# Building the expert gates from three bf16 one-hot products instead of one float32 product

**Profiler page.** One profiled execution on the slowest core, in us unless ns is written; L12 is line 12 of the kernel. 1 busy time (PEld: TensorE's weight loads), 2 busy tenths in 40 slices (PEclk: granted clock), 3 DMA queues, 4 the chain that ended last, 5 costly groups with the idle time before them and its releaser, 6 DMA issues.

```text
span 2643.4 us, 42738 instructions
## 1 busy us (share of the span) xinstructions
PE 2606.3 (99%) x14610; PEld 2247.4 (85%) x14610; DVE 1694.6 (64%) x3143; ACT 1484.6 (56%) x2552; POOL 641.0 (24%) x350
## 2 busy tenths in 40 slices
PE   8999999999999999999999999999999999999998
PEld 7789999998888887789999997888888887878887
DVE  4568757885555565459567875555567756555774
ACT  4445578875445454454578875454455545554553
POOL 0007877760000000018877740000001000001000
PEclk9999999999999999999999999999999999999999
DMA  6245544446555554345544446555556555534564
GB/s 221 88 160 175 183 160 144 144 144 205 195 193 191 193 171 141 108 158 178 182 155 142 143 155 206 191 192 194 193 169 202 188 194 168 167 109 162 167 190 153
DMA packets 124320, 447.51 MB, mean 169 GB/s; under 512 B 14312, under 2 KB 14952, under 8 KB 123936
## 3 DMA queue, kind: packets, MB, share of 16 engines
q1 hardware_dynamic: 120096, 434.16, 50.3%
q0 software_dynamic: 2608, 9.08, 1.2%
q10 hardware_dynamic: 1488, 2.59, 0.3%
HBM read 444.74 MB, written 1.05 MB: 169 GB/s over the span
## 4 chain that ended last, share of the span: by engine, by line
PE 94%; DVE 2%; ACT 2%; issue 1%; DMA 0%; ACTq 0%; POOL 0%; DVEq 0%
PE ps L824 42%; PE ps L780 19%; PE ps L785 10%; PE ps L1042 4%; PE ps L796 4%; PE ps L802 4%; PE ps L799 4%; PE ps L1113 1%; PE ps L1013 1%; PE ps L1059 1%; PE ps L731 0%; PE ps L885 0%; ACT w_hi L420 0%; DVE stats L1938 0%; PE ps L1228 0%
## 5 line engine op out<-in xcount | busy, mean ns | idle before, releaser
L420 ACT CAST w_hi<-ring 128x1024 fp32r<-128x1024 f32 (+1 forms) x812 | 851.6, 1049 | 822.0 <-PE ps L824 524.3
L432 DVE TENSOR_TENSOR w_lo<-ring,w_hi 128x1024 fp32r<-128x1024 f32 (+1 forms) x633 | 772.9, 1221 | 555.5 <-ACT w_hi L420 545.9
L432 POOL TENSOR_TENSOR w_lo<-ring,w_hi 128x1024 fp32r<-128x1024 f32 (+1 forms) x179 | 429.4, 2399 | 1595.8 <-ACT w_hi L420 1397.3
L824 PE MATMUL ps<-w_hi,x_parts 128*128 128x512 f32 x2976 | 745.1, 391 | 2.9 <-ACT w_hi L420 1.4
L824 PEld LDWEIGHTS ps<-w_hi,x_parts 128*128 128x128 f32 x2976 | 554.3, 188 | 123.6 <-issue 6.4
L780 PE MATMUL ps<-x_parts,w_hi 128*128 128x512 f32 x2208 | 564.4, 397 | 0.1
L780 PEld LDWEIGHTS ps<-x_parts,w_hi 128*128 128x128 f32 x2208 | 396.2, 189 | 71.2 <-ACT w_hi L420 0.3
L824 PE MATMUL ps<-w_lo,x_parts 128*128 128x512 f32 x1488 | 402.7, 389 | 0.3 <-DVE w_lo L432 0.3
L824 PEld LDWEIGHTS ps<-w_lo,x_parts 128*128 128x128 f32 x1488 | 278.2, 188 | 59.4 <-DVE w_lo L432 1.7
L785 PEld LDWEIGHTS ps<-x_parts,w_lo 128*128 128x128 f32 x2208 | 300.9, 190 | 22.8
L785 PE MATMUL ps<-x_parts,w_lo 128*128 128x256 f32 x2208 | 307.5, 282 | 0.0
(11 more groups left out here) (285 smaller groups left out, 2324.4 us busy)
## 6 DMA issues: line engine op xcount, KB each, us to landing
ring<-in_u SPq DMA_DIRECT2D x256, 512.0 KB, 3.3
ring<-in_v SPq DMA_DIRECT2D x256, 512.0 KB, 4.2
ring<-in_ffn_in SPq DMA_DIRECT2D x88, 512.0 KB, 3.6
ring<-in_ffn_out SPq DMA_DIRECT2D x44, 512.0 KB, 3.7
ring<-in_wq SPq DMA_DIRECT2D x32, 512.0 KB, 3.3
ring<-in_ple_gate SPq DMA_DIRECT2D x16, 512.0 KB, 3.3
SC<-in_rows POOLq DMA_DIRECT2D x11, 512.0 KB, 4.9
ring<-in_a_qk SPq DMA_DIRECT2D x8, 512.0 KB, 4.5
```

Source lines behind the costliest of these rows:

```text
L420: nc.scalar.copy(part(w_hi, i)[:, used(name)], tile(i)[:, used(name)]).then_inc(tiles_hi, 1)
L432: eng.tensor_tensor(part(w_lo, i)[:, at], tile(i)[:, at], part(w_hi, i)[:, at], ALU.subtract).then_inc(tiles_low[LOW[n][0]], 1)
L824: mm = nc.tensor.matmul(acc[:, 2 * tb + f, 0:cnt], x[:, k + c, tb * P:(tb + 1) * P], part(w, i)[:, at:at + cnt], start=(first and n == 0 a ...
```

**Starting point.**

| What | us |
|---|---|
| Time, median of 3 runs | 2644.06 (2643.52 to 2646.43) |
| Span of the profiled execution | 2643.4 |
| PE / DVE / ACT / POOL busy over the span | 2606.3 / 1694.6 / 1484.6 / 641.0 |
| PE busy in each of the windows of 40 or 50 us between 350 and 600, and between 1300 and 1600 | all of it |
| DVE / ACT / POOL busy in 480 to 520, in the stretch of the groups | 32.73 / 33.74 / 28.42 of 40 |
| PE products of the groups (L1042), 1024 instructions, two for each float32 product | 135.2 in sum |
| Start of the hi products of two tiles in a row without a group | 602.74 and 605.53 |
| Granted TensorE clock in all these windows | 1.00 |
| GpSimd remainder of one tile, mean (L432) | 2.40 |
| DVE product or comparison of 128x512 values (L1815, L2202) in 360 to 583, mean | 0.68 and 0.69 |
| Last step of the routing on DVE, and transposes of `routes` on PE (PE's end wakes DVE), second layer | 1297.58 and 1328.78 |

**Reference program.**

```python
s1, i1 = lax.top_k(s[:, :, 0], K)                      # K = 16, 8 heads, 128 keys each
s2, i2 = lax.top_k(s[:, :, 1], K)
cand_s = (s1[..., :, None] + s2[..., None, :]).reshape(T, PEER_HEADS, K * K)
cand_i = (i1[..., :, None] * PEER_N_KEYS + i2[..., None, :]).reshape(T, PEER_HEADS, K * K)
top_s, top_pos = lax.top_k(cand_s, K)
expert_idx = jnp.take_along_axis(cand_i, top_pos, axis=-1)
gates = jax.nn.softmax(top_s, axis=-1)
...
ub = jnp.take(u, eb, axis=0)
act = jax.nn.gelu(jnp.einsum('thkd,td->thk', ub, xb), approximate=False)
vb = jnp.take(v, eb, axis=0)
return jnp.einsum('thk,thkd->td', gb * act, vb)
```

**Change tried.** The one-hot matrices become bf16, and the gate is split into three bf16 pieces whose sum is the gate. VectorE writes both one-hot matrices of a group in one comparison (128x1024) and multiplies the tile matrix by two of the pieces (two 128x512 products); ScalarE multiplies by the third (four 128x128 products). The comparison before that was a subtraction on GpSimd, an absolute value and a clipped ramp on ScalarE, is gone. TensorE adds three bf16 products for each token where it had one float32 product. GpSimd takes the remainder of every tile of `u`; before, VectorE took every second one in the stretch of the groups. The groups now begin at tile 45 and follow four of five tiles, to tile 123.

```diff
@@ -65,9 +65,10 @@
 EXPERT_TILES = 128
 GROUP = 4
 GROUPS = T // GROUP
-LOOPED_U = 48
-FIRST_GROUP = 52
-EXPS_AT = 40
+PIECES = 3
+LOOPED_U = 40
+ROUTES_AT = 42
+FIRST_GROUP = 45
 RET_H = 4
 
 
@@ -138,13 +139,26 @@
             (f"ple_proj{layer}", 4)]
 
 
+def after(n):
+
+    return FIRST_GROUP + (5 * n) // 4
+
+
+GROUP_AT = {after(n): n for n in range(GROUPS)}
+
+
+def groups_before(j):
+
+    return sum(after(n) < j for n in range(GROUPS))
+
+
 def u_slot(layer, j):
 
-    return SLOT[f"u{layer}"] + j + min(max(j - FIRST_GROUP, 0), GROUPS)
+    return SLOT[f"u{layer}"] + j + groups_before(j)
 
 
 def group_slot(layer, n):
-    return u_slot(layer, FIRST_GROUP + n) + 1
+    return u_slot(layer, after(n)) + 1
 
 
 def tiles_with_gates(layer, j):
@@ -154,7 +168,7 @@
 
 def gated_before(j):
 
-    return GROUP * min(max(j - FIRST_GROUP, 0), GROUPS)
+    return GROUP * groups_before(j)
 
 
 def turn(name):
@@ -191,7 +205,7 @@
 
     if name in TURNED_STAGES:
         return j == 0
-    return name in ("u0", "u1") and (j < FIRST_GROUP or (j < FIRST_GROUP + GROUPS and j % 2 == 1))
+    return name in ("u0", "u1")
 
 
 def low_counts():
@@ -271,12 +285,13 @@
             return ps[:, 4 + s % 4, :]
 
         rows = SC[:, 2 * 1024:4 * 1024].rearrange("p (r n) -> p r n", r=2)
-        gated_rows = shaped(SC[:, 0:1024], 2, GROUP, P)
-        place = shaped(SC[:, 1024:2048], 2, GROUP, P)
-        distance = shaped(SC[:, 2048:3072], 2, GROUP, P)
+        gated_rows = shaped(SC[:, 512:2048].bitcast(BF16), 2, PIECES, GROUP, P)
+        one_hots = shaped(SC[:, 2048:3072].bitcast(BF16), 2, 2, GROUP, P)
+        gate_low = SC[:, 3584:3584 + T]
+        gate_rest = SC[:, 0:T]
+        rounded = SC[:, T:2 * T].bitcast(BF16).rearrange("p (k t) -> p k t", k=2)
         gelus = shaped(SC[:, 3072:3584], 2, T)
         routes = ps[:, 0:2, :]
-        slots = SC[:, 3584:3584 + T]
 
         def gelu_of(j):
 
...
@@ -629,7 +642,7 @@
 
             def load_p(layer):
 
-                moved(pool, group_slot(layer, GROUPS - 1))
+                pool.wait_ge(gate_rows, 2 * (GROUPS * layer + 1))
                 pool.dma_start(pT, a[f"p{layer}"]).then_inc(p_in, 16)
 
             def experts(layer):
@@ -643,19 +656,8 @@
                 for j in range(LOOPED_U, EXPERT_TILES):
                     if low_on_pool(name, j):
                         take_low(pool, name, j)
-                    if j == FIRST_GROUP + GROUPS:
+                    if j == EXPERT_TILES - 8:
                         load_p(layer)
-                    n = j - FIRST_GROUP + 2
-                    if n == 0:
-                        pool.wait_ge(routes_turned, layer + 1)
-                    if 0 <= n < GROUPS:
-
-                        if n >= 2:
-                            pool.wait_ge(place_rows, GROUPS * layer + n - 1)
-                        of = slots[:, GROUP * n:GROUP * n + GROUP]
-                        nc.gpsimd.tensor_tensor(distance[:, n % 2], iota[:, None, :].to_broadcast([P, GROUP, P]),
-                                                of[:, :, None].to_broadcast([P, GROUP, P]), ALU.subtract
-                                                ).then_inc(distances, 1)
 
             def scale_first(name):
 
@@ -1020,7 +1022,7 @@
                 with pe.Fori(0, LOOPED_U // BODY, 1) as turns:
                     for j in range(BODY):
                         split_tall(f"u{layer}", j, u_slot(layer, j), turns)
-                for j in range(LOOPED_U, LOOPED_U + 2):
+                for j in range(LOOPED_U, ROUTES_AT):
                     split_tall(f"u{layer}", j, u_slot(layer, j))
 
                 pe.wait_ge(routes_ready, layer + 1)
@@ -1036,17 +1038,20 @@
 
                     s = group_slot(layer, n)
                     slot_free(pe, s)
-                    pe.wait_ge(gate_rows, GROUPS * layer + n + 1)
-                    pe.wait_ge(place_rows, GROUPS * layer + n + 1)
+                    pe.wait_ge(gate_rows, 2 * (GROUPS * layer + n + 1))
+                    pe.wait_ge(one_hots_ready, GROUPS * layer + n + 1)
+                    pe.wait_ge(gate_low_rows, GROUPS * layer + n + 1)
                     for t in range(GROUP):
-                        mm = nc.tensor.matmul(bank(s)[:, t * P:(t + 1) * P], place[:, n % 2, t],
-                                              gated_rows[:, n % 2, t], start=True, stop=True)
+                        for piece in range(PIECES):
+                            mm = nc.tensor.matmul(bank(s)[:, t * P:(t + 1) * P], one_hots[:, n % 2, 1, t],
+                                                  gated_rows[:, n % 2, piece, t],
+                                                  start=(piece == 0), stop=(piece == PIECES - 1))
                     full(mm, s)
 
-                for j in range(LOOPED_U + 2, EXPERT_TILES):
+                for j in range(ROUTES_AT, EXPERT_TILES):
                     (split_twin if j >= FIRST_GROUP else split_tall)(f"u{layer}", j, u_slot(layer, j))
-                    if 0 <= j - FIRST_GROUP < GROUPS:
-                        gate_group(j - FIRST_GROUP)
+                    if j in GROUP_AT:
+                        gate_group(GROUP_AT[j])
 
                 pe.wait_ge(p_in, 16 * (layer + 1))
                 for c in range(2):
@@ -1523,47 +1528,41 @@
 
                     s = group_slot(layer, n)
                     slot_here(act, s)
-                    tiles = slice(FIRST_GROUP + n + 1, EXPERT_TILES)
+                    tiles = slice(after(n) + 1, EXPERT_TILES)
                     S.copy(expert_tokens[:, GROUP * n:GROUP * n + GROUP, tiles].rearrange("p t e -> p e t"),
                            bank(s).rearrange("p (t e) -> p e t", t=GROUP)[:, tiles, :]).then_inc(gates_kept, 1)
 
-                def distances_of(n):
-
-                    act.wait_ge(distances, GROUPS * layer + n + 1)
-                    S.activation(distance[:, n % 2], distance[:, n % 2], ACT.Abs).then_inc(distances_abs, 1)
-
-                def places(n):
-
-                    act.wait_ge(distances_abs, GROUPS * layer + n + 1)
+                def low_rows(n):
+
+                    act.wait_ge(one_hots_ready, GROUPS * layer + n + 1)
                     if n >= 2:
                         slot_here(act, group_slot(layer, n - 2))
-                    S.activation(place[:, n % 2], distance[:, n % 2], ACT.Relu, scale=-1.0, bias=1.0
-                                 ).then_inc(place_rows, 1)
+                    for t in range(GROUP):
+                        at = GROUP * n + t
+                        ins = S.mul(gated_rows[:, n % 2, 2, t], one_hots[:, n % 2, 0, t], gate_low[:, at:at + 1])
+                    ins.then_inc(gate_low_rows, 1)
 
                 for j in range(2, BODY):
                     take_high(act, f"u{layer}", j)
                     experts(j - 2)
-                with act.Fori(1, EXPS_AT // BODY, 1) as turns:
+                with act.Fori(1, LOOPED_U // BODY, 1) as turns:
                     for j in range(BODY):
                         take_high(act, f"u{layer}", j, turns)
                         experts(j - 2, turns)
                 act.wait_ge(softmax_wanted, layer + 1)
                 S.activation(FV[:], FV[:], ACT.Exp).then_inc(softmax_exps, 1)
-                for j in range(EXPS_AT, EXPERT_TILES):
+                for j in range(LOOPED_U, EXPERT_TILES):
                     take_high(act, f"u{layer}", j)
                     if j - 2 < FIRST_GROUP:
                         experts(j - 2)
                     else:
                         second_of(j - 2)
-                    n = j - FIRST_GROUP
-                    if 0 <= n < GROUPS:
-                        places(n)
+                    if j in GROUP_AT:
+                        low_rows(GROUP_AT[j])
                     if j - 2 >= FIRST_GROUP:
                         experts_with_gates(j - 2)
-                    if 0 <= n - 2 < GROUPS:
-                        keep_gates(n - 2)
-                    if 0 <= n + 1 < GROUPS:
-                        distances_of(n + 1)
+                    if j - 2 in GROUP_AT:
+                        keep_gates(GROUP_AT[j - 2])
                 take_high(act, f"v{layer}", 0)
                 for j in range(EXPERT_TILES - 2, EXPERT_TILES):
                     second_of(j)
@@ -2188,25 +2187,38 @@
                 routing(layer)
                 gates_from_exps(layer)
                 dve.wait_ge(routes_here, layer + 1)
-                V.tensor_copy(slots, routes[:, 0, T:2 * T]).then_inc(routes_turned, 1)
+                gates = routes[:, 1, 0:T]
+                step(V.tensor_copy(rounded[:, 0], gates))
+                wait()
+                tt(gate_rest, gates, rounded[:, 0], ALU.subtract)
+                wait()
+                step(V.tensor_copy(rounded[:, 1], gate_rest))
+                wait()
+                tt(gate_low, gate_rest, rounded[:, 1], ALU.subtract)
+                step(V.tensor_copy(routes[:, 1, :], rounded.rearrange("p k t -> p (k t)")))
+                wait()
 
```

(35 more changed lines are left out.)

**Outcome.** Slower: a run takes 2.3% more time than it did.

The changed kernel takes 2707.16 us (median of 4 runs, 2705.75 to 2707.94) against 2643.8 us on the same chip: a ratio of 1.0229 (95% interval 1.0217 to 1.0242), 63.4 us more. It is slower, and the time lies in the forecast range.

A forecast was written before the change was run, and what follows sets the result against it. TensorE bounds before, VectorE's turn with its wait for ScalarE after: plus 47 to 57 us per layer, less some 5 for groups made ahead, gives plus 84 to 104 us. Predicted 2732 us, range 2690 to 2770.

The forecast's parts named there:

- TensorE bounds before and would not after: Stretch of the groups: TensorE busy without a gap before; after, five tiles take VectorE 20.5 to 21.1 us, TensorE only about 16.8.
- bf16 would not speed VectorE up: VectorE's comparison 1.22 us, products 0.69 each; other side: about 1.8 together, time about 2616 us; chance of faster 0.11.
- the wait for ScalarE can't be filled: VectorE's loop: the 0.96 us wait for two gelus and the gates' copy stays, because both engines' lists are in order.
- the remainder leaving VectorE frees nothing: VectorE's loop: the remainder that leaves fell mostly into the wait for ScalarE, so its removal frees nothing.
- the turn: VectorE's loop with matrices and application: 2.7 + 0.42 + 0.96 + 0.68 = 4.76 us, against 3.66 before.
- The matrices: VectorE's group matrices: one 1.22 us comparison of 1024 columns and two products of 0.69, about 2.7 us with gaps.
- The application with the restart: End of VectorE's turn: applying the gates and starting over, 0.68 us.
- A turn with matrices alone: VectorE's turn without an application, one in five tiles: about 4.1 us.
- the first groups of the layers: Start of each layer's groups: the first two are made ahead, which takes some 5 us off per layer.
- TensorE's gain: TensorE's groups: 0.90 us each shortened to about 0.7, for 128 groups 25 to 31 us off TensorE.
- The twelve bf16 products: A group on TensorE: half the 0.11 us spacing of a float32 product's halves, twelve times, is 0.66 us.

**Why the prediction was right, and what was mis-sized.**

**The main cause.** The change made the kernel 2.3% slower (63.4 us) because it lengthened what VectorE does ahead of its wait for ScalarE, in a loop that had almost no time left, while the work it took off VectorE, the remainders, had lain inside that wait. In each turn VectorE makes a group's matrices, sums the halves of a finished tile, waits until ScalarE has done two gelus and a copy with that sum, and applies the gates. Before, this took 3.66 us, 0.20 of them slack (a wait for TensorE's tile), and TensorE's tile with its group took 3.69. After, it takes 4.44 us, because the matrices take 2.45 us instead of 1.40, of which the slack gives back only 0.20, while the wait of 0.97 for ScalarE stays. Two runs show it. With VectorE's comparison cut to half its columns (one of the two one-hot matrices is left out, so the gates land in wrong places) the kernel lost about 64 us, the whole slowdown (ratio to before 0.9988). With all the work kept and only the sum moved ahead of the products, so that ScalarE had it when its own products were done, it lost about 62 us (ratio 0.9996). With the third bf16 product of each token and ScalarE's work for it left out, the kernel took 2711.67 us: no gain. TensorE's clock fell in parts of that run, but where it stayed up five tiles took as long as in the changed kernel, within 0.03 us, so TensorE's products and ScalarE's multiplications weren't the cause.

**That TensorE bounds before and would not after: right.** Before, it was busy in the whole stretch; after, it waits for VectorE's sums, 35.1 us in the first layer's groups alone.

**That bf16 would not speed VectorE up: right.** A 128x512 product with one operand in PSUM took 0.684 us in bf16 and 0.687 in float32. The Trainium skill says the same ("VectorE: DVE Perf Modes", the perf-mode tier table: a tensor_tensor with any operand in PSUM runs at the single rate); this trace agrees. The operand in PSUM is float32 in both kernels, so the runs don't tell whether its place or its type holds the rate down.

**That the wait for ScalarE can't be filled: right for the order as written, wrong as a general statement.** The wait was 0.97 us in the changed kernel. But moving one instruction of VectorE's list cut it to 0.61 and took five tiles from 19.6 to 17.7 us. It is a property of the two lists, not of the work. And work that needs nothing from ScalarE's gelus does fit into it: with a remainder of 1.21 us put back there, the stretch from the sum to the application grew from 1.39 to 1.47 us.

**That the remainder leaving VectorE frees nothing: right, but for about 11 us.** With the remainders shared between VectorE and GpSimd as before, the kernel was only that much slower still.

**The size: 88 us forecast, 63 measured.** The mis-sized term is the turn: 4.76 us forecast, 4.44 measured. The matrices were put at 2.7 us and took 2.45. The forecast took 0.69 us for each of the two products, and gaps of about 0.1 us; but where the next instruction doesn't wait for a product, it starts 0.60 us after it. The application with the restart was put at 0.68 and took 0.60. A turn with matrices alone was put at 4.1 and took 3.67; 4.1 is about what comes out if the full wait of 0.96 stays in it, but without the copy of the gates it is 0.59. So five tiles took 19.6 us instead of 20.5 to 21.1, and 32 rounds of the missing 0.9 to 1.5 us are 29 to 48 us; against this the forecast had taken off about 10 us for the first groups of the layers, for which the measured time leaves no room: 32 x (19.61 - 17.55) is 66, only 3 more than measured. The 63.4 us lie below the 84 to 104 that the prediction's own sum gives, and inside the stated range only because that was set wider, at 46 to 126 us more than before.

**TensorE's gain: 25 to 31 us forecast, 20 measured.** It was hidden until VectorE had time enough: with VectorE's comparison halved and its sum moved ahead of the products, TensorE was again without a gap and the kernel was 21.8 us faster than before (ratio 0.9920). A tile with its group then took 3.53 us instead of 3.69. The twelve bf16 products were sized rightly (0.66 forecast, 0.65 measured), but they replace 0.81 us and not 0.90: 0.09 of a group's cost is that the next tile's first products take longer, and that stays.

**The groups at four of five tiles: the part that helped.** With a group behind every tile from 45 on the kernel was about 26 us slower than the changed one, because each tile then took a full turn of 4.44 us.

**What to carry to other kernels.**

Before moving work from the busiest engine to another, lay out one turn of every other engine's list, with its waits. An engine that is 80% busy can be almost without slack, and one whose busy time falls (32.73 to 29.86 of 40 us here) can still become the bound, since a wait inside a hand-off to another in-order engine counts like work. Work added in front of such a wait goes straight into the period, work inside it is nearly free (1.21 us cost 0.08), and the cheapest repair may be to move the instruction that starts the hand-off ahead of the new work.

**What the runs showed of the hardware.**

When the third bf16 piece was left out, TensorE had less work, waited longer, and its clock fell again and again. In the changed kernel the granted clock was 1.00 in every window of the groups; without the third piece it was 0.93 to 0.97 in windows of 40 us. First the timeline of TensorE in that run, then its windows (columns as above; the clock is the number behind POOL's count):

```profile
475.46 0.62 PE L1045 MATMUL ps<-SC 128*128 128x128 bf16 x8
478.15 3.04 PE L782 MATMUL ps<-x_parts,w_hi 128*128 128x512 f32 x8 [2.06 <-DVE tops L1888]
480.99 1.74 PE L787 MATMUL ps<-x_parts,w_lo 128*128 128x256 f32 x8
```

```profile
478.00:480.00 2.00, 1.85 (x6) 1.56 (x7) 1.03 (x4) 1.85 (x5) 0.54 (x2) 0.74 0.32 51
480.00:482.00 2.00, 2.00 (x8) 1.71 (x8) 1.97 (x3) 0.17 (x1) 2.00 (x1) 0.50 0.54 211
482.00:484.00 2.00, 2.00 (x17) 1.79 (x16) 1.03 (x4) 1.23 (x4) 0.34 (x1) 0.90 0.26 53
```

TensorE was idle for 2.06 us, began its hi products, and ran at half the clock, the 1.2 GHz level, from within 478 to 480 until within 482 to 484: eight hi products took 3.04 us instead of 2.09, eight low ones 1.74 instead of 1.11. It isn't the length of the gap alone that decides: in the changed kernel 60 gaps of up to 1.9 us came without a fall, while in this run the clock fell behind one of 1.84 us (hi products at 1392.51) and not behind one of 2.36 (at 1589.96, where the granted clock stayed at 1.00 until 1596). What else decides was not tried. A fall costs time although VectorE sets the pace, because TensorE's tile then reaches the sum late: of 27 rounds of five tiles 14 took 0.17 to 0.35 us more than the same round of the changed kernel, 13 of them with a granted clock of 0.91 to 0.96, and the other 13 took the same within 0.03. Together that is 3.6 of the 4.3 us by which this kernel's span is longer than the changed one's (2708.3 against 2704.0).

ScalarE's four products of 128x128 took 1.28 us, 0.39 for one alone and 0.30 from one to the next, the same in sum as VectorE's two products of 128x512: in one instruction of 128 columns ScalarE needs half of the 0.60 us in which VectorE does 512. The bf16 products of TensorE, each with a weight load of its own, followed each other at (0.84 - 0.22) / 11 = 0.056 us. The Trainium skill ("TensorE: Matmul & The Clock Gate", Back-to-back issue gap) gives N / 2.4 + 2.5 ns as the gap of an isolated matmul at the full clock, 55.8 ns for the 128 columns here, but about 81 ns per matmul for a stream of pairs of weight load and matmul. This trace has such pairs and shows the 56 ns, not the 81.
